# Second block: the mixer's output product as seven half-size products per pair of tiles

## The edit

The output product becomes four pairs of the seven scheme. The first pair runs whole. Of the last three pairs, products 5 and 3, which only the second half of the positions needs, are held back to the end, in two banks; the column sum of the first half stands ahead of the last pair's held products. Four weight sums per pair (`out_sums`) and the differences of the merged activations (`merged_turn`) are new on VectorE, as are the mixing steps. The squares and the scaling of the output move from PSUM to the mixed result in SBUF; for three pairs those of the second half stand behind the gains of the first. The weight sums of the next feed-forward (`sums(FFN2)`, `sums(FFN2 + 1)`) move behind the mixing of the first half and are taken in parts.

```diff
@@ -300,6 +302,24 @@
             for c in range(3):
                 block = self.take_blocks(name, name, 1, 4 * HALF_TILES[c] * P, 3 * p + c)[0]
                 block.after = units[1] if c == 2 else Chunk(1, first_chunk + 2 * p + c)
+
+    def held_pairs(self, name):
+
+        self.pair(name, P, False)
+        for p in range(1, KD // 2):
+            self.take_units(name, 2)
+        xs = self.take_units(name, 2)
+        units = self.units[name]
+        for p in range(1, KD // 2):
+            pair = Pair([units[2 * p], units[2 * p + 1], xs[p // 3]], P, False, [1, 2, 7, 6, 4, 5, 3])
+            pair.at[5], pair.at[3] = (xs[p // 3], 2 * ((p - 1) % 2)), (xs[p // 3], 2 * ((p - 1) % 2) + 1)
+            if p == 1:
+                pair.fills = {6, 4}
+            if p == 2:
+                pair.opens = {1, 4}
+            self.pairs[name].append(pair)
+        for p in range(KD // 2):
+            self.take_blocks(name, name, 1, SLOT, p)[0].after = units[2 * p + 1]
 
     def paired_leads(self, name, n, norm):
...
@@ -895,6 +915,9 @@
             if per_layer and (l.__class__ is not int or l):
                 n = n + l * per_layer
             return n
+
+        def out_slot(l, i):
+            return (DEPTH * (FK + 3 * KD // 2) + l * PAIRS2 + FFN2 - KD // 2 + i) % SUM_RING
 
...
@@ -1637,11 +1660,11 @@
 
                 column_sums(name, ones, [sq2[:, KD // 2, :], sq2[:, KD // 2 + 1, :]], [[pre_sum], []], l)
 
-            def post_sum(name, half, l, tiles_=(0, 1, 6, 7), n_squares=1):
+            def post_sum(name, half, l, tiles_=(0, 1, 6, 7), n_squares=1, summed_by_half=False):
 
                 u = plan.units[name][half]
                 begin(u, 0, l)
-                if half == 0:
+                if half == 0 or summed_by_half:
                     pe.wait_ge(sum_ready, T.next(sum_ready))
                 for k in tiles_:
...
@@ -1679,7 +1702,7 @@
                 base = (DEPTH + 2 * l + f - 1) * (FK + 3 * KD // 2) + 12 * (l + f - 1)
                 before = "mpost" if f == 2 else "f2post" if l else None
                 leading(f"f{f}up", f"f{f}pre", l, base, None, before is not None,
-                        (lambda: post_sum("mpost", 1, l, (0, 1, 4, 5, 6, 7), 2)) if f == 2
+                        (lambda: post_sum("mpost", 1, l, (0, 1, 4, 5, 6, 7), 2, True)) if f == 2
                         else (lambda: post_sum("f2post", 1, l - 1)) if l else None)
 
...
@@ -1853,35 +1876,32 @@
                         begin(u, 0, l)
                         product(bank[u.bank][:, 0:SEQ], x, 4 * (m % 4), ob2[:, 4 * b:4 * b + 4], 0, SEQ, 4
                                 ).then_inc(bank_full[u.bank], 1)
-                out_units, out_blocks = plan.units["wo2"], plan.blocks["wo2"]
-                for m in range(KD // 2):
-                    u = out_units[m]
-                    if m % 2 == 0:
-                        landed(out_blocks[m // 2], 0, l)
-                    begin(u, 0, l)
-                    product(bank[u.bank][:, 0:SEQ], out_blocks[m // 2], m % 2 * KD, merged2, 0, SEQ,
-                            ready=(lambda k: pe.wait_ge(merged_ready, T.next(merged_ready))) if m == 0 else None
-                            ).then_inc(bank_full[u.bank], 1)
-
-                def out_half(m, u, at_, c0):
-                    return product(bank[u.bank][:, at_:at_ + P], out_blocks[m // 2], m % 2 * KD, merged2, c0, c0 + P)
-
-                u = out_units[KD // 2]
-                begin(u, 0, l)
-                for m in range(KD // 2, KD):
-                    if m % 2 == 0:
-                        landed(out_blocks[m // 2], 0, l)
-                    mm = out_half(m, u, (m - KD // 2) * P, 0)
-                mm.then_inc(bank_full[u.bank], 1)
-                for m in range(KD // 2, KD):
-                    u = out_units[KD // 2 + 1 + (m - KD // 2) // 2]
-                    if m % 2 == 0:
-                        begin(u, 0, l)
-                    mm = out_half(m, u, m % 2 * P, P)
-                    if m % 2:
-                        mm.then_inc(bank_full[u.bank], 1)
-                    if m == KD // 2:
-                        post_sum("mpost", 0, l, (0, 1, 4, 5, 6, 7))
+                out_blocks, out_pairs = plan.blocks["wo2"], plan.pairs["wo2"]
+                t1, t2, t4 = merged2_t
+
+                def out_wait(what, k):
+                    if what in ("b11", "b21"):
+                        pe.wait_ge(merged_ready, T.next(merged_ready))
+                    elif what == "t3" and k == 0:
+                        pe.wait_ge(turned_ready, T.next(turned_ready, 4))
+
+                def out_part(j, part):
+                    act = Halves(merged2, lambda k: t1[:, k, :], lambda k: t2[:, k, :], lambda k: t4[:, k, :], 0, KD // 2, 0, P,
+                                 lambda what, k: None if j else out_wait(what, k))
+                    seven(out_blocks[j], out_slot(l, j), out_pairs[j], KD // 2, act, osums_made, osums_used, True, True, l,
+                          wsum, None, None, part)
+
+                for p in (1, 2):
+                    for j in range(2):
+                        out_part(j, (p,))
+                out_part(0, (7, 6, 5, 3, 4))
+                out_part(1, (7, 6, 4))
+                for j in (2, 3):
+                    out_part(j, (1, 2, 7, 6, 4))
+                for j in (1, 2, 3):
+                    if j == 3:
+                        post_sum("mpost", 0, l, (0, 1, 4, 5, 6, 7), 2, True)
+                    out_part(j, (5, 3))
                 ffn(2, l)
 
...
@@ -2468,6 +2461,29 @@
                     if not after:
                         A.next(resa_ready, KD)
                         A.next(res_ready, KD)
+
+                def post_held(name, raw, after):
+
+                    table(EXP_LN)
+                    units = plan.units[raw]
+                    first, second = slice(0, P), slice(P, SEQ)
+
+                    def pair_square(m, x, squared):
+                        a_(hn[:, m:m + 2, X0 + x.start:X0 + x.stop], yb[:, m:m + 2, x], ACT.Square).then_inc(squared, 1)
+                        act.wait_ge(squared, A.sent(squared))
+                        for i in (m, m + 1):
+                            a_(yb[:, i, x], yb[:, i, x], ACT.Copy, scale=p2(l, name, i))
+
+                    for p in range(KD // 2):
+                        first_product(p, units[2 * p], units[2 * p - 4] if p >= 2 else None)
+                        emptied(act, units[2 * p + 1], l)
+                        pair_square(2 * p, first if p else slice(0, SEQ), post_sq if p < 2 else last_sq)
+                    post_half(name, 0)
+                    first_gains(after, l)
+                    for p in range(1, KD // 2):
+                        emptied(act, units[KD + p // 3], l)
+                        pair_square(2 * p, second, post_sq if p < 2 else last_sq)
+                    post_half(name, 1)
 
                 pre("f1pre", lambda: first_product(0, plan.units["f1up"][0], None), l > 0)
                 up("f1up")
...
@@ -3505,14 +3524,75 @@
                     rescaled_second()
                     sums(nxt + 1, 1)
 
-                def post():
-
-                    dve.wait_ge(post_sq, V.next(post_sq, KD // 2))
-                    v.tensor_tensor(hn[:, 0:2, X], hn[:, 0:2, X], hn[:, 2:4, X], ALU.add).then_inc(sum_ready, 1)
-                    sums(FFN2)
-                    sums(FFN2 + 1)
+                def out_sums(i):
+
+                    b, n, q = plan.blocks["wo2"][i], KD // 2, out_slot(l, i)
+                    if i == 0:
+                        dve.wait_ge(gsums_used, (l + 1) * GATE_PAIRS)
+                    if i == SUM_RING:
+                        full_bank(plan.units["wo2"][1], 0, l)
+                    dve.wait_ge(slot_landed[b.slot], (count(b, 0, l) + 1) * 16)
+                    a11, a12, a21, a22 = (tile_of(b, x * n, n) for x in range(4))
+                    s1, s2, s4 = (wsum[:, q, x, 0:n * P] for x in range(3))
+                    v.tensor_tensor(s1, a21, a22, ALU.add).then_inc(osums_made, 1)
+                    first = V.sent(osums_made)
+                    v.tensor_tensor(a21, a11, a21, ALU.subtract).then_inc(osums_made, 1)
+                    V.sent(osums_made)
+                    dve.wait_ge(osums_made, first)
+                    v.tensor_tensor(s2, s1, a11, ALU.subtract).then_inc(osums_made, 1)
+                    dve.wait_ge(osums_made, V.sent(osums_made))
+                    v.tensor_tensor(s4, a12, s2, ALU.subtract).then_inc(osums_made, 1)
+                    V.sent(osums_made)
+
+                def merged_turn(i):
+
+                    n = KD // 2
+                    t1, t2, t4 = merged2_t
+                    b11, b21 = merged2[:, 0:n, 0:P], merged2[:, n:KD, 0:P]
+                    b12, b22 = merged2[:, 0:n, P:2 * P], merged2[:, n:KD, P:2 * P]
+                    if i == 0:
+                        dve.wait_ge(merged_ready, V.made["merged_ready"])
```

(72 more changed lines are left out.)

## The computation

```python
def hybrid_mixer(...):
    ...
    merged = (jax.nn.sigmoid(g_diff) * (a_out @ w_diff_o)
              + jax.nn.sigmoid(g_sb) * (b_out @ w_sb_o)
              + jax.nn.sigmoid(g_moba) * (c_out @ w_moba_o))
    return merged @ w_out            # (256, 1024) @ (1024, 1024)

def second_block(...):
    for l in range(DEPTH):           # DEPTH = 2
        x = x + 0.5 * rms_norm(swiglu(rms_norm(x, g_ffn1_pre[l]), ...), g_ffn1_post[l])
        mixed = hybrid_mixer(rms_norm(x, g_mix_pre[l]), ...)
        x = x + rms_norm(mixed, g_mix_post[l])
        x = x + 0.5 * rms_norm(swiglu(rms_norm(x, g_ffn2_pre[l]), ...), g_ffn2_post[l])
```

## Baseline

| what | value |
|---|---|
| time, median of 3 | 3312.8 us |
| profiled execution | 3311.22 us, span 3309.4 us |
| TensorE matmul (PE) busy | 3261.9 us, 99% |
| VectorE (DVE) busy | 2164.4 us, 65% |
| ScalarE (ACT) busy | 685.2 us, 21% |
| chain that ended last | PE 94%, DVE 2%, ACT 2%, DMA 1% |
| granted TensorE clock | 0.998 of full |

### Its profile

One profiled execution on the slowest core, in us unless ns is written; L12 is line 12 of the kernel. 1 busy time (PEld: TensorE's weight loads), 2 busy tenths in 40 slices (PEclk: granted clock), 3 DMA queues, 4 the chain that ended last, 5 costly groups with the idle time before them and its releaser, 6 DMA issues.

```text
span 3309.4 us, 54875 instructions
## 1 busy us (share of the span) xinstructions
PE 3261.9 (99%) x22870; PEld 2935.1 (89%) x22870; DVE 2164.4 (65%) x4319; ACT 685.2 (21%) x1683; POOL 187.3 (6%) x140
## 2 busy tenths in 40 slices
PE   8999999999999999999999999999999999999999
PEld 6888756888888889879999999988999999988999
DVE  3588643466553167855799785766586886665685
ACT  2101542012221021242122111123211212032211
POOL 0000000005443400000000000000000000000000
PEclk9999999999999999999999999999999999999999
DMA  6244002223223444413454444633445444633443
GB/s 243 85 180 153 26 26 89 86 82 128 88 89 124 143 165 156 161 39 140 168 197 163 169 171 166 187 132 115 153 167 167 165 163 164 195 117 128 153 167 127
DMA packets 71414, 458.20 MB, mean 138 GB/s; under 512 B 8048, under 2 KB 14840, under 8 KB 19072
## 3 DMA queue, kind: packets, MB, share of 16 engines
q1 hardware_dynamic: 66528, 446.03, 38.9%
q10 hardware_dynamic: 4640, 8.68, 1.3%
HBM read 448.10 MB, written 1.07 MB: 136 GB/s over the span
## 4 chain that ended last, share of the span: by engine, by line
PE 94%; DVE 2%; ACT 2%; DMA 1%; issue 0%; ACTq 0%; SPq 0%; DVEq 0%
PE bank L1382 68%; PE bank L1075 12%; PE bank L1198 3%; PE bank L1725 3%; PE bank L1228 1%; PE bank L1140 1%; PE bank L1125 1%; PE bank L1246 1%; PE bank L1782 1%; PE bank L1327 1%; PE bank L1305 0%; PE bank L1562 0%; PE bank L1316 0%; PE bank L1822 0%; PE bank L1649 0%
## 5 line engine op out<-in xcount | busy, mean ns | idle before, releaser
L1382 PE MATMUL bank<-normed,weight_ring 128*128 128x128 f32 (+1 forms) x5664 | 787.6, 294 | 7.7 <-ACT normed L1963 3.3
L1382 PEld LDWEIGHTS bank<-normed,weight_ring 128*128 128x128 f32 x5664 | 729.8, 192 | 44.1 <-issue 12.1
L1382 PE MATMUL bank<-normed,mixer_small 128*128 128x128 f32 (+1 forms) x3232 | 410.6, 281 | 0.0
L1382 PEld LDWEIGHTS bank<-normed,mixer_small 128*128 128x128 f32 x3232 | 388.8, 192 | 4.9
L1382 PE MATMUL bank<-region_a,weight_ring 128*128 128x128 f32 (+1 forms) x2128 | 294.4, 293 | 0.6 <-DVE region_a L2947 0.6
L1382 PEld LDWEIGHTS bank<-region_a,weight_ring 128*128 128x128 f32 x2128 | 272.1, 192 | 11.7 <-issue 2.0
L1382 PE MATMUL bank<-turned,weight_ring 128*128 128x256 f32 (+1 forms) x1136 | 223.6, 341 | 0.0
L1382 PEld LDWEIGHTS bank<-turned,weight_ring 128*128 128x128 f32 x1136 | 185.9, 191 | 21.2 <-issue 2.3
L3028 DVE TENSOR_TENSOR mixer_small<-weight_ring 128x512 f32<-128x512 f32 (+1 forms) x160 | 107.5, 672 | 84.4 <-PE bank L1382 71.8
L1382 PE MATMUL bank<-region_a,mixer_small 128*128 128x128 f32 (+1 forms) x1232 | 161.8, 282 | 0.0
L1382 PE MATMUL bank<-turned,mixer_small 128*128 128x128 f32 (+1 forms) x896 | 153.0, 322 | 1.1 <-DVE turned L3048 1.1
(11 more groups left out here) (357 smaller groups left out, 4844.7 us busy)
## 6 DMA issues: line engine op xcount, KB each, us to landing
weight_ring<-w_ada SPq DMA_DIRECT2D x48, 1024.0 KB, 5.7
weight_ring<-w_up SPq DMA_DIRECT2D x44, 1024.0 KB, 4.8
weight_ring<-w_f1up SPq DMA_DIRECT2D x44, 1024.0 KB, 4.8
weight_ring<-w_f2up SPq DMA_DIRECT2D x44, 1024.0 KB, 4.8
weight_ring<-w_gt SPq DMA_DIRECT2D x32, 1024.0 KB, 4.8
weight_ring<-w_qk SPq DMA_DIRECT2D x24, 1024.0 KB, 4.9
weight_ring<-w_v SPq DMA_DIRECT2D x20, 1024.0 KB, 5.5
weight_ring<-w_pj SPq DMA_DIRECT2D x16, 1024.0 KB, 4.9
```

The costliest lines, as they stand in the source:

```text
L1382: mm = nc.tensor.matmul(bank[u.bank][:, pair.columns(p)], lhs(k), rhs(k), start=begins and p in pair.opens and k == 0, stop=ends and p in ...
```

## On the chip

Change in run time: +0.14%.

Over 20 executions of each kernel the changed one takes 3316.87 us (median; 3313.01 to 3321.04), the kernel before 3313.14 us (3309.88 to 3316.81). The medians are 3.7 us (0.11%) apart. The ratio of the two sets on record, which is not that of the medians, is 1.0014, 95% interval 1.0008 to 1.0020: slower by 0.14%, inside the band of 0.2%. The profiled execution of the changed kernel took 3313.01 us, span 3311.2 us. It is one of the quickest of the 20, so its span understates the difference.

What follows compares the result with a forecast made beforehand. The prediction took TensorE to set the output stage's time: per layer 3.2 us saved against 4.4 us idle, 1.2 us lost, 2.4 in all, less 0.7 for the weights: +1.7 us, 3314.5 us, range 3309.5 to 3319.

Steps and rivals of the forecast that it cites:

- The saving: Output product on TensorE: 224 records at 0.112 us take 25.1 us against 28.3, saving 3.2 us per layer.
- VectorE has room: Output stage: VectorE is busy for only 9.5 us of 29.6 and has room for the weight sums.
- The first loss: Behind the first column sum: TensorE has 4.9 us of work against about 7.1, so 2.2 us idle per layer.
- The second loss: Second column sum: two further pairs to mix, square and scale behind the gains delay it by about 2.2 us per layer.
- The 0.7 us gained on weights: Second layer: the weight ring is freed earlier, so the 0.7 us wait for weights should go.
- The strongest way to the other side: Behind the output product: ScalarE and VectorE overlap better, idle is 2 us per layer, time 3309.7 us.

## Looking back

### Why the prediction was right

Forecast was 3314.5 us, 1.7 us over the kernel before, in a range of 3309.5 to 3319, and "within 0.2%" as the likeliest. Measured were 3316.87 us against 3313.14, 3.7 us over (ratio 1.0014, 1.0008 to 1.0020). Two more comparisons on other occasions gave 3314.57 against 3311.93 us (ratio 1.0007, 0.9999 to 1.0016) and 3314.36 against 3313.09 us (1.0007, 0.9998 to 1.0015); each of these alone does not tell the kernels apart. The direction and the band held, and so did the terms for TensorE's work and its waits. By the traces the changed stages cost 2.1 us in all. The size in the times came out larger than forecast: 0.7 us were credited for a wait that is no fixed cost, the lower clock of some executions had no term, and a part stays open.

Lengths below run from the start of the output product to the first product of the next feed-forward that uses a weight sum: 38.04 us in the kernel before and 39.06 us in the changed one, in each of the two layers when nothing else disturbs them.

**The main cause.** The output product does less TensorE work than before, and more time than that is lost behind it, because the change leaves too little of it to do while the norm runs. Per layer 3.1 us are saved and 4.1 us lost. With the first column sum (the product that starts the norm of the first half) moved one held pair ahead, so that 16 more matmul records (1.8 us) stand behind it, and two steps of the next weight sums moved later on VectorE, both layers became shorter by 1.79 us each, and the kernel took 3309.20 us, where the changed one took 3314.57 and the one before 3311.93 (ratio to before 0.9995, 0.9986 to 1.0004). In the trace a layer is then 37.28 us long, under the 38.04 of the kernel before, while the products are the same. VectorE idled 0.79 us before it rescaled in the changed kernel, so the moved weight sums had not been in the way.

**The saving: right.** It was put at 3.2 us per layer: 224 records of 128 columns at 0.112 us, 25.1 us against 28.3. In the trace after, 208 of them run from 2338.08 to 2361.41 (0.112 us each) and the last 16 from 2362.75 to 2364.53: 25.1 us. The old product took 28.2 us (2337.33 to 2366.88, less 1.34 of the column sum), so 3.1 us were saved. Seven products instead of eight are 12.5% fewer columns, but the time falls by 11%, since the 256-column records that gave way cost only 0.216 us each (the 16 of one old tile took 3.45 us), less than two of 128 columns.

**VectorE has room: right.** Its busy time in the stage rose from 9.5 to 15.6 us, in 27 us, and the first 208 records of TensorE saw no gap.

**The first loss, too little work behind the first column sum: right.** Forecast were 6.8 us from that sum to the last gain, and 2.2 us idle, counted from 7.1 us of which 0.3 had no stated source. The last gain ended 6.8 us after the sum began (2361.52 to 2368.34). The feed-forward's first two products were through 7.3 us after it (2361.41 to 2368.69), in which TensorE had 44 records, 4.9 us of work: 2.4 us lost.

**The second loss, three pairs to square behind the gains: right.** Forecast were 2.2 us more. From there to the end of the second column sum (2371.79) pass 3.1 us for 12 records, 1.3 us of work: 1.8 us lost. Together 4.1 us were lost and 4.4 forecast; the first was put a little low and the second a little high. The squares followed at steps of 1.03 to 1.05 us (2368.37, 2369.42, 2370.45), close to the 1.1 us that the prediction had read from the feed-forward's single pair. With the squares ahead of the scalings each layer became 1.0 us shorter and the kernel took 3312.43 us (ratio 1.0000, 0.9991 to 1.0009). Holding back only one pair put all the idle ahead of the second sum (stops of 2.31 and 0.62 us) and left the layer at 39.01 us, against 39.06: what counts is the chain from the first sum through rstd, rescaling, gains and squares to the second, against the TensorE work that lies beside it, and not how many pairs are held.

**The 0.7 us gained on weights: wrong in kind.** The wait for weights in the second layer stood in one trace of the kernel before and was counted as a fixed cost. A second trace of the same kernel does not have it (38.03 us for the layer instead of 39.04), so the change could not be credited with removing it every time. Without it the second block is 2.1 us longer (1251.5 against 1249.4 us), which is 1.03 us per layer; the forecast was 1.2.

**The clock: missing from the sum.** In some executions the granted clock falls behind the stops. In one trace of the changed kernel it fell from 1.00 to 0.50 (from 2.4 to 1.2 GHz) within 4 us of TensorE's first stop behind the output product, and the first layer took 40.94 us instead of 39.06; the kernel with one pair held shows 0.51 over 3 us at the same place and 39.81 us instead of 39.01. The two quicker traces of the changed kernel, both of the kernel before, and the other two variants show 1.00 there. The mean granted clock over a whole execution is on record for these executions, on three occasions; the variants ran on the second:

| kernel | stops in the first layer, us | mean clock at or below 0.997, second occasion | first | third |
|---|---|---|---|---|
| before | 0 | 1 of 33 | not on record | 2 of 32 |
| first column sum one pair earlier | 1.34 | 0 of 10 | | |
| squares first | 1.74 | 4 of 10 | | |
| changed | 2.49 | 3 of 11 | 11 of 20 | 5 of 11 |
| one pair held | 2.93 | 8 of 10 | | |

A low mean is more frequent in three of the four kernels with stops than in the kernel before; beyond that the numbers do not follow the length of the stops closely. The mean counts falls at any place, and unchanged code has them too: a 10 us window behind 1460 us shows 0.83 to 0.92 in both traces of the kernel before. That the stops cause the falls at this place is what the place itself suggests; it was not tried.

Nor does the clock account for all that the times show above the 2.1 us of the traces. At a mean clock of 0.998 the changed kernel took 3313.81 us (7 executions) against 3312.46 (17) on the second occasion, 1.4 us more, and 3313.06 (4) against 3312.84 (23) on the third, 0.2 us more. On the first, where the distance was 3.7 us, it took 3316.18 us (7) at the same clock; the clocks of the kernel before are not on record there. So that part of the 3.7 us stays open.

The Trainium skill, page "TensorE: Matmul & The Clock Gate", section "What's actually happening", says that a gate passes the array's clock at a rate set by how busy TensorE has been recently, and its table has two states, 1.2 and 2.4 GHz. By that rule a stage that stops and starts can lose its clock, and the trace agrees: 1.00 and 0.50 are what the windows show. The same page, section "A second HAM failure mode: psum-queue depth-cycling", describes short pauses between groups of matmuls that make the clock swing; in the trace of the changed kernel the fall likewise follows stops of under 1 us each.

**The strongest way to the other side** was that ScalarE and VectorE overlap better and only 2 us are lost per layer. In the changed kernel they did not. It took moving the first column sum to get near it: 72 records (8.0 us of work) in 10.37 us, 2.3 us lost.

### What to carry to other kernels

Work that is held back to cover a chain on other engines counts only from the step that starts the chain. Here the matmuls saved ahead of the norm brought nothing while the reduction that starts the norm left less TensorE work behind it than the chain takes (about 7 us to the last gain, 9.4 us to the last square). Where several tiles end together, do the step that others wait for (the squares) for all of them before the step that nobody waits for so soon (the scalings). A wait of about 1 us for a transfer in one trace is no fixed cost: look at a second trace before counting it.

### What was not expected of the hardware

Behind stops of TensorE that add up to 2.5 us the granted clock fell in one of three traces of the changed kernel: 1.00 down to 0.50 for about 7 us, 17 records in 3 busy us instead of 30, and a layer 1.9 us longer.

The part of the kernel that the change does not touch ended its first block at 2058.95 and 2060.72 us in the two traces of the kernel before, at 2059.71, 2059.71 and 2063.56 in the three of the changed one, and at 2059.67, 2061.07 and 2061.73 in its variants. One pair of traces can't show a difference of 2 us in the whole span. A stage without waits for transfers and at the full clock repeated to 0.01 us.
